# A dense gate matrix built once from fp32 one-hot rows, half of it spooled to DRAM, and gathered rows summed in two accumulators

## The chip, the cores and the metric

The kernel runs on one core of a Trainium2 chip. The metric is the time of one execution on the device, in microseconds (us). The core has five engines that run their own instruction streams and meet at semaphores: PE (TensorE, matrix products into PSUM), DVE (VectorE), ACT (ScalarE), POOL (GpSimd, which here issues the indirect gathers) and SP (SyncE, which here only issues DMAs). Sixteen DMA engines move the data of all queues.

## The reference

A decoder block on 512 tokens of width 1024 in fp32: a mixer (sliding-window attention and a gated MLP side by side), and then the part that this change concerns, a PEER feed-forward with 16384 experts of one neuron each. For each token and each of 8 heads the 16 best pairs of two sub-keys (128 x 128) are chosen; expert number = first key x 128 + second key, and the gates are a softmax over the 16 scores:

```python
def block(args):
    xb, eb, gb = args
    u = jnp.take(expert_down, eb, axis=0)
    a = jax.nn.gelu(jnp.einsum('tkd,td->tk', u, xb), approximate=False)
    w = jnp.take(expert_up, eb, axis=0)
    return jnp.einsum('tk,tkd->td', gb * a, w)
```

## The kernel before, in words

The 512 tokens are four blocks of 128. Up to about 510 us the mixer, the queries and the key scores of all tokens run. After that the experts' tables are applied in two ways at once.

Tokens 0 to 255 (`DT` = 256, the dense half) go through all 16384 experts: 128 tiles of 128 experts each. One tile has one first key i, and its 128 experts are the 128 second keys j. SP loads 0.5 MB of `down_tiles` and 0.5 MB of `up` per tile into rings of four (lines 513 to 520). PE multiplies (`tile_products`, 16 instructions into `mm`), ACT applies Gelu (`tile_activations`), DVE multiplies by the tile's column of the gate matrix (`tile_weights`), and PE adds weights times `up` into four PSUM banks (`tile_sums`). PE takes the products of tile t + 2 ahead of the sums of tile t. The down load of tile n + 1 is issued behind the up load of tile n, which waits for the sums of tile n - 4.

Tokens 256 to 511 (two blocks, `GATHER_B`) gather their chosen rows: in each of 16 units (a block and a head) POOL gathers 16 rows of `down` and 16 rows of `up` per token, 0.5 MB per gather, into rings of four. DVE forms dot products of four rows (`dot_products`), ACT applies Gelu, and DVE adds four scaled rows to the accumulator `acc[:, 0]` (`weighted_rows`); a unit has four such parts and eight dense tiles, two per part, and between them DVE finds the best keys of the next unit. In `weighted_rows` each addition waits for the one before it.

The gate matrix of the dense half, with 128 second keys on the partitions and 256 tokens x 128 first keys along them, would be 128 KB a partition. `gate_mat` holds half of that, two quarters of 32 first keys. A quarter is built in 32 batches of eight tokens (`BATCH`, `BATCHES`): DVE makes one-hot rows of the first key times the gate, the gate split into three bf16 parts (`first_key_rows`), and some one-hot rows of the second key; ACT makes the other rows of the second key out of a Square and a Relu (`second_key_rows`); PE multiplies them, 24 bf16 products of 32 columns (`gate_products`); ACT copies the result into `gate_mat` (`store_gates`). Quarter 0 is built alone, from 516 to 600 us, before the experts start. Quarters 1 to 3 are built inside units 0 to 11, one batch (`gate_step`) per tile, each a quarter ahead of its use; units 12 to 15 build nothing. All orders are written out by hand; each engine runs its own list in order, in rolled loops.

Of the kernel before, what the change touches and what calls it, by code (L numbers as in the profile page):

```python
# [30 lines left out]
P = 128  # L31
# [22 lines left out]
BATCH = 8  # L54
SHARE = 5
BATCHES = DT // BATCH
assert BATCHES == QUNITS * TILES_UNIT
TRING = 4
# [110 lines left out]
def hybrid_block(nc, x, cols, c_row, rows, w_ada, w_in, w_s, b_s, sinks, w_out, w_query, keys, down, up,  # L169
                 down_tiles, cos_tab, sin_tab, masks, ident_in, iota_in, out):  # L170
    MM, TR = matmul_uses(), transpose_uses()
    x1_dram = nc.dram_tensor("x1_kept", (NB, P, D), F32, kind="Internal").ap()
    with ExitStack() as ctx:
# [43 lines left out]

        hot_j = at_keys(BATCH * P).bitcast(BF16).rearrange("p (r t j) -> p r t j", r=2, t=BATCH)
        hot_i = at_keys(3 * BATCH * QT).bitcast(BF16).rearrange("p (r a t i) -> p r a t i", r=2, a=3, t=BATCH)
        first_hot = at_keys(BATCH * QT // 2).bitcast(BF16).rearrange("p (t i) -> p t i", t=BATCH)  # L220
        gate_rest = at_keys(DT)
        gate_parts = at_keys(3 * DT // 2).bitcast(BF16).rearrange("p (a t) -> p a t", a=3)
        far = at_keys(BATCH * P // 2).bitcast(BF16)
        key_now = at_keys(2 * BATCH).rearrange("p (r t) -> p r t", r=2)
        one = at_keys(1)
        x1_dense = W[:, 2816:2816 + DENSE_B * D].rearrange("p (b n) -> p b n", b=DENSE_B)
        gate_mat = W[:, 6144:6144 + DT * 2 * QT].rearrange("p (t i) -> p t i", t=DT)
# [59 lines left out]
        zeros = weights[:, TRING - 1, 0:P]  # L287
        diag2 = weights.rearrange("p r t -> p (r t)")[:, 0:4 * P]
# [106 lines left out]
        key_now_ready = sem("key_now_ready")  # L395
        zeros_ready = sem("zeros_ready")
        far_ready = sem("far_ready")
        hot_i_ready = sem("hot_i_ready")
        hot_j_ready = sem("hot_j_ready")
        gate_full = sem("gate_full")  # L400
        gate_stored = sem("gate_stored")
        act_full = sem("act_full")
# [45 lines left out]
        def _(sp):  # L448
# [64 lines left out]
            with sp.Fori(0, TILES // TRING, 1) as i:  # L513
                for r in range(TRING):
                    n = i * TRING + r
                    sp.wait_ge(act_full, n + 1)
                    sp.dma_start(tile_down[r], down_tiles[bass.ds(n, 1)].rearrange("o p k n -> (o p) k n")
                                 ).then_inc(tile_down_in[r], 16)
                    sp.wait_ge(tile_done, n + 1)
                    sp.dma_start(tile_up[r], up[bass.ds(n * P, P), :]).then_inc(tile_up_in[r], 16)  # L520

            sp.wait_ge(gate_full, 2 + QUARTERS * BATCHES)
# [62 lines left out]
        def _(act):  # L585
# [153 lines left out]
            def second_key_rows(n, side, tokens):  # L739


                act.wait_ge(key_now_ready, n + 1)

                act.wait_ge(hot_j_ready, n + 1)
                for t in range(tokens):
                    last = nc.scalar.activation(far[:, t * P:(t + 1) * P], iota[:], ACT.Square,  # L746
                                                bias=key_now[:, side, t:t + 1], scale=-1.0)
                last.then_inc(far_ready, 1)
                act.wait_ge(far_ready, n + 1)
                nc.scalar.activation(hot_j[:, side, 0:tokens].rearrange("p t j -> p (t j)"), far[:, 0:tokens * P],  # L750
                                     ACT.Relu, bias=one, scale=-1.0).then_inc(hot_j_ready, 1)

            def store_gates(n, side, quarter, t0):

                act.wait_ge(gate_full, n + 3)
                nc.scalar.activation(
                    gate_mat[:, bass.ds(t0, BATCH), quarter % 2 * QT:(quarter % 2 + 1) * QT],
                    tr[:, side, 0:BATCH * QT].rearrange("p (t i) -> p t i", t=BATCH), ACT.Copy
                ).then_inc(gate_stored, 1)
# [852 lines left out]
```

## Time and profile before

| | |
|---|---|
| median of three runs | 1789.01 us (1783.87 to 1791.07) |
| profiled execution | 1792.98 us |
| its span | 1791.2 us |
| DVE busy | 1361.5 us (76%) |
| PE busy | 1416.9 us (79%) |
| ACT busy | 668.5 us (37%) |
| POOL busy | 633.7 us (35%) |
| DMA moved | 469.61 MB, mean 262 GB/s |

Busy time is time in which an instruction of the engine ran; waits are not in it. The span has three stages: the mixer and the scores up to about 510 us, the first quarter of gates from 516 to 600 us, and the experts from 612 to 1771 us. A share of the whole span therefore says little on any one stage.

### The profile page before, as it was taken

What the parts mean: (1) busy time and instruction counts of PE and PEld (TensorE: products, weight loads), DVE (VectorE), ACT (ScalarE), POOL (GpSimd) and SP (SyncE); (2) the same over time, 40 slices, a digit from 0 to 9 for tenths busy, and PEclk for the clock granted to TensorE, in tenths of its full rate; (3) what the DMA queues carried; (4) which work ended last, traced back from release to release, by engine and by line L of the source; (5) the groups of instructions that cost most, each with busy time, mean ns of one, the idle gap of its engine ahead of it and who ended that gap; (6) DMA issues with size and microseconds to landing.
All of it is one profiled execution on the core that took longest, in us unless ns stands there. A gap on an engine that the chain in (4) does not pass through costs nothing.

```text
span 1791.2 us, 26582 instructions
## 1 busy us (share of the span) xinstructions
PE 1416.9 (79%) x7646; PEld 933.4 (52%) x7646; DVE 1361.5 (76%) x2900; ACT 668.5 (37%) x1721; POOL 633.7 (35%) x553
## 2 busy tenths in 40 slices
PE   1678696789933699888888888888888888988984
PEld 0345445458822465555555555555555555555652
DVE  4683333787877588888989889888898987877866
ACT  2012312221159545445454454545445543011011
POOL 0000000000020155365553645546555365555562
PEclk9888898889965699999999999998999999999997
DMA  9950021014340198898988989889898898989985
GB/s 365 352 211 0 12 95 59 1 60 141 106 189 0 35 357 326 310 384 303 364 325 304 386 304 367 333 313 361 304 371 333 315 369 314 409 353 363 410 348 234
DMA packets 131837, 469.61 MB, mean 262 GB/s; under 512 B 14528, under 2 KB 16320, under 8 KB 131648
## 3 DMA queue, kind: packets, MB, share of 16 engines
q0 software_dynamic: 73728, 268.47, 39.1%
q1 hardware_dynamic: 57040, 196.74, 29.0%
q10 hardware_dynamic: 1008, 3.67, 0.5%
q8 instruction: 28, 0.46, 0.1%
q14 instruction: 33, 0.27, 0.0%
HBM read 464.63 MB, written 4.19 MB: 262 GB/s over the span
## 4 chain that ended last, share of the span: by engine, by line
DVE 39%; PE 16%; issue 14%; DMA 13%; DVEq 8%; ACT 5%; POOL 3%; SPq 1%; ACTq 0%; POOLq 0%
DVE x_sb L1219 10%; DMA work<-in_down,staged 10%; DVE work L1206 8%; PE mm L1337 6%; DVE W L1186 5%; DVEq L1185 4%; PE mm L1432 4%; PE mm L1385 3%; ACT W L746 2%; DVE wring L867 2%; DVE W L1181 2%; POOL work L562 2%; DMA wring<-in_w_ada 1%; DMA work<-in_up,staged 1%; PE att_ps L1448 1%
## 5 line engine op out<-in xcount | busy, mean ns | idle before, releaser
L1481 PE MATMUL mm<-h2T,wring 128*128 128x256 f32 x2048 | 464.5, 380 | 11.5 <-ACT work L765 11.5
L1481 PEld LDWEIGHTS mm<-h2T,wring 128*128 128x128 f32 x2048 | 389.5, 191 | 120.3 <-issue 73.0
L746 ACT ACTIVATE W<-iota,W 128x128 bf16<-128x128 f32 x928 | 284.0, 387 | 259.6 <-DVE W L1180 259.6
L562 POOL DMA_INDIRECT work<-in_down,staged x256 | 295.9, 1156 | 237.8 <-DVE work L1206 156.9
L562 POOL DMA_INDIRECT work<-in_up,staged x256 | 300.5, 1174 | 223.7 <-DVE x_sb L1219 158.1
L1206 DVE CUSTOM_DVE_ANT_0 work<-work,x_sb 128x1024 bf16<-128x1024 f32 x256 | 303.0, 1224 | 68.3 <-DMA work<-in_down,staged 67.0
L1219 DVE SCALAR_TENSOR_TENSOR x_sb<-work,x_sb 128x1024 f32<-128x1024 f32 x256 | 329.0, 1285 | 32.0 <-DMA work<-in_up,staged 5.9
L1473 PE MATMUL tr<-W 128*128 128x32 bf16 x3072 | 99.5, 180 | 160.4 <-ACT W L750 150.4
L1473 PEld LDWEIGHTS tr<-W 128*128 128x128 bf16 x3072 | 90.8, 98 | 190.5 <-ACT W L750 172.7
L1492 PE MATMUL sc<-wring,work 128*128 128x512 f32 x256 | 146.6, 702 | 22.7 <-DVE work L1225 22.1
L787 ACT ACTIVATE work<-work 128x4 f32<-128x4 f32 x64 | 13.2, 205 | 384.4 <-DVE work L1206 384.4
L1492 PE MATMUL sc<-h2T,work 128*128 128x512 f32 x256 | 131.2, 637 | 29.1 <-DVE work L1225 29.0
L1186 DVE TENSOR_TENSOR W<-W 128x768 bf16<-128x768 bf16 x128 | 122.7, 959 | 20.5 <-issue 19.9
L750 ACT ACTIVATE W<-W 128x1024 bf16<-128x1024 bf16 (+1 forms) x128 | 136.7, 1068 | 4.2
L539 POOL TENSOR_TENSOR st<-st,halves 128x1 f32<-128x1 f32 (+1 forms) x16 | 11.1, 703 | 358.9 <-DVE st L845 319.8
L1337 PE MATMUL mm<-h2T,wring 128*128 128x256 f32 x512 | 118.3, 394 | 9.1 <-DVEq L1133 6.9
L573 POOL COPY staged<-W 128x16 uint32 x16 | 19.2, 1202 | 285.5 <-DVE x_sb L1219 174.9
L1337 PEld LDWEIGHTS mm<-h2T,wring 128*128 128x128 f32 x512 | 100.7, 198 | 25.3 <-DVEq L1133 7.9
L1385 PE MATMUL mm<-W,work 128*128 128x512 f32 (+1 forms) x256 | 103.6, 567 | 4.9 <-DMA W<-in_w_in 3.6
L1225 DVE TENSOR_TENSOR work<-work,W 128x256 f32<-128x256 f32 x128 | 76.8, 600 | 35.3 <-issue 23.4
L1317 PE MATMUL tr<-ident,work 128*128 128x128 f32 x176 | 31.8, 338 | 68.4 <-DMA work<-in_rows 36.2
L1492 PEld LDWEIGHTS sc<-wring,work 128*128 128x128 f32 x256 | 49.1, 211 | 64.8 <-issue 36.6
(208 smaller groups left out, 1619.3 us busy)
## 6 DMA issues: line engine op xcount, KB each, us to landing
wring<-in_down_tiles SPq DMA_DIRECT2D x128, 512.0 KB, 8.2
wring<-in_up SPq DMA_DIRECT2D x64, 512.0 KB, 6.7
h2T<-in_up SPq DMA_DIRECT2D x64, 512.0 KB, 5.1
wring<-in_w_ada SPq DMA_DIRECT2D x48, 512.0 KB, 6.4
wring<-in_w_query SPq DMA_DIRECT2D x32, 512.0 KB, 3.3
W<-in_w_in SPq DMA_DIRECT2D x3, 2048.0 KB, 17.3
W<-in_w_out SPq DMA_DIRECT2D x1, 4096.0 KB, 15.5
work<-in_down,staged POOLq DMA_INDIRECT x256, 8.5
```

What stands on the lines that cost most here:

```text
L562: nc.gpsimd.indirect_dma_start(ring[:, r % RING], None, table, bass.IndirectOffsetOnAxis(ap=staged[:, side, r:r + 1], axis=0),).then_inc(a ...
L746: last = nc.scalar.activation(far[:, t * P:(t + 1) * P], iota[:], ACT.Square, bias=key_now[:, side, t:t + 1], scale=-1.0)
L750: nc.scalar.activation(hot_j[:, side, 0:tokens].rearrange("p t j -> p (t j)"), far[:, 0:tokens * P], ACT.Relu, bias=one, scale=-1.0).then_ ...
L1186: V.tensor_tensor(hot_i[:, side], first_hot.unsqueeze(1).broadcast_to([P, 3, BATCH, QT]), gate_parts[:, :, bass.ds(t0, BATCH)].unsqueeze(3 ...
L1206: V.tensor_tensor_reduce(out=dot_junk[:, r % 2], in0=down_ring[:, r], in1=h2[:, b], scale=1.0, scalar=0.0, op0=ALU.mult, op1=ALU.add, accu ...
L1219: V.scalar_tensor_tensor(acc[:, 0], up_ring[:, r], coef[:, part, r:r + 1], acc[:, 0], ALU.mult, ALU.add).then_inc(up_free, 1)
L1225: V.tensor_tensor(weights[:, t % TRING], weights[:, t % TRING], gate_mat[:, :, bass.ds(i * TILES_UNIT + (q % 2 * QT + t), 1)].rearrange("p ...
L1337: last = T.matmul(mm[:, bank, 0:2 * P], w[:, k], h2T[:, half, k], start=(k == 0), stop=(k == KD - 1))
L1385: last = T.matmul(mm[:, bank, 0:n], actT[:, k], win_sb[:, k, first:first + n], start=(k == 0), stop=(k == KD - 1))
L1473: last = T.matmul(tr[:, side, t * QT:(t + 1) * QT], hot_j[:, side, t], hot_i[:, side, part, t], start=(part == 0), stop=(part == 2))
L1481: last = T.matmul(mm[:, bank, 0:DT], tile_down[slot][:, k], h2T[:, 0, k], start=(k == 0), stop=(k == KD - 1))
L1492: last = T.matmul(y_bank[b][half], weights[:, slot, b * P:(b + 1) * P], tile_up[slot][:, half * 512:(half + 1) * 512], start=False, stop=F ...
```

## The change

The whole gate matrix is built before the experts start, in 64 batches of four tokens, each for all 128 first keys. DVE makes both one-hot rows in fp32, per token one is_equal over 128 columns and one is_equal times the gate, with the token's keys and gate as operands per partition (`hot_rows`); ACT makes no rows any more and the split into three parts is gone. PE takes one fp32 product of 128 x 128 x 128 per token. ACT copies quarters 0 and 1 into `gate_mat` and quarters 2 and 3 into a stage of 8 tokens (two stages), which ACT sends to DRAM, `gates_kept`, in 32 stores of 256 KB (`spool`, `spool_gates`). SP reads quarter 2 back into the place of quarter 0 once its last column is used, and quarter 3 into the place of quarter 1, between the tile loads. The units carry no `gate_step`. In `weighted_rows` the even rows go to `acc[:, 0]` and the odd ones to `acc_odd`, each addition waits for the one before the last, and the two sums are added at the end of a block.

```diff
-BATCH = 8
-SHARE = 5
+BATCH = 4
...
+SPOOL_T = 2 * BATCH
+SPOOLS = DT // SPOOL_T
...
+    gates_dram = nc.dram_tensor("gates_kept", (2, P, DT, QT), F32, kind="Internal").ap()
...
-            with sp.Fori(0, TILES // TRING, 1) as i:
-                for r in range(TRING):
-                    n = i * TRING + r
...
+            for q in range(QUARTERS):
+                with sp.Fori(q * QT // TRING, (q + 1) * QT // TRING, 1) as i:
+                    for r in range(TRING):
+                        tile_loads(i * TRING + r, r)
+                if q < 2:
+                    if q == 0:
+                        for side in range(2):
+                            sp.wait_ge(gate_spooled[side], 16 * (SPOOLS // 2))
+                    sp.wait_ge(weights_ready, (q + 1) * QT)
+                    sp.dma_start(gate_mat[:, q].rearrange("p t i -> p (t i)"),
+                                 gates_dram[q].rearrange("p t i -> p (t i)")).then_inc(gate_back[q], 16)
...
-            def second_key_rows(n, side, tokens):
...
+            def store_gates(n, side, t0):
 
                 act.wait_ge(gate_full, n + 3)
...
+                rows_ = tr[:, side].rearrange("p (t q i) -> p q t i", t=BATCH, q=QUARTERS)
+                nc.scalar.activation(gate_mat[:, :, bass.ds(t0, BATCH), :], rows_[:, 0:2], ACT.Copy)
+                return rows_[:, 2:4]
+
+            def spool(m, side):
+
+                act.wait_ge(gate_stored, 2 + 2 * (m + 1))
+                act.dma_start(gates_dram[:, :, bass.ds(m * SPOOL_T, SPOOL_T), :].rearrange("q p t i -> p q (t i)"),
+                              gate_stage[:, side].rearrange("p q t i -> p q (t i)")
+                              ).then_inc(gate_spooled[side], 16)
+
+            def spool_gates(m, side):
+
+                for j in range(2):
+                    rows_ = store_gates(m * 2 + j, j, m * SPOOL_T + j * BATCH)
+                    nc.scalar.activation(gate_stage[:, side, :, j * BATCH:(j + 1) * BATCH, :], rows_,
+                                         ACT.Copy).then_inc(gate_stored, 1)
...
+            spool_gates(0, 0)
+            spool_gates(1, 1)
+            spool(0, 0)
+            with act.Fori(1, SPOOLS // 2, 1) as i:
                 for side in range(2):
...
+                    act.wait_ge(gate_spooled[side], i * 16)
+                    spool_gates(i * 2 + side, side)
+                    spool(i * 2 + (side - 1), 1 - side)
+            spool(SPOOLS - 1, 1)
...
-            def split_gates():
...
-            def first_key_rows(n, side, quarter, t0, share):
...
+            def hot_rows(i, r):
+
+                V.tensor_copy(key_now[:, r], picked[:, :, bass.ds(i * (8 * BATCH) + r * (4 * BATCH), 4 * BATCH)])
+                dve.drain()
+                for m in range(4):
+                    side = m % 2
+                    dve.wait_ge(gate_full, i * 8 + (4 * r + m + 1))
+                    for t in range(BATCH):
+                        at_ = m * BATCH + t
+                        V.tensor_scalar(hot_j[:, side, t], iota[:], key_now[:, r, 1, at_:at_ + 1], None, ALU.is_equal)
+                        last = V.tensor_scalar(hot_i[:, side, t], iota[:], key_now[:, r, 0, at_:at_ + 1],
+                                               key_now[:, r, 2, at_:at_ + 1], ALU.is_equal, ALU.mult)
+                    last.then_inc(hot_ready, 1)
...
-                    dve.wait_ge(up_free, unit * TOPK + (part + 1) * RING + r)
-                    V.scalar_tensor_tensor(acc[:, 0], up_ring[:, r], coef[:, part, r:r + 1], acc[:, 0],
+                    dve.wait_ge(up_free, unit * TOPK + (part + 1) * RING + r - 1)
+                    total = acc_odd if r % 2 else acc[:, 0]
+                    V.scalar_tensor_tensor(total, up_ring[:, r], coef[:, part, r:r + 1], total,
...
-                gate_step(q, i, 2 * part)
...
                 for t in range(BATCH):
-                    for part in range(3):
-                        last = T.matmul(tr[:, side, t * QT:(t + 1) * QT], hot_j[:, side, t], hot_i[:, side, part, t],
-                                        start=(part == 0), stop=(part == 2))
+                    last = T.matmul(tr[:, side, t * P:(t + 1) * P], hot_j[:, side, t], hot_i[:, side, t],
+                                    start=True, stop=True)
```

What this does to the lists of the engines shows at three places. ACT while the gates are built, one batch before (Square into `far`, Relu into `hot_j`, copy out of `tr`; all names but `tr` and `iota` are pieces of `W`):

```order
L746 ACTIVATE W<-iota,W 128x128 [waits hot_j_ready,key_now_ready]
L746 ACTIVATE W<-iota,W 128x128 x4
L750 ACTIVATE W<-W 128x640 [waits far_ready]
L755 REGISTER_ALU
L756 ISA [waits gate_full]
L756 ACTIVATE W<-tr 128x8x32
```

ACT at the same place now, one stage of two batches (`work` is the stage, `gates_kept` the DRAM copy):

```order
L750 ISA [waits gate_spooled0]
L752 ISA [waits gate_full]
L752 ACTIVATE W<-tr 128x2x128
L766 ACTIVATE work<-tr 128x2x128
L750 REGISTER_ALU
L752 ISA [waits gate_full]
L752 ACTIVATE W<-tr 128x2x128
L766 ACTIVATE work<-tr 128x2x128
L757 REGISTER_ALU
L758 ISA [waits gate_stored]
L758 DMA gates_kept<-work 128x2x256
L750 ISA [waits gate_spooled1]
```

The rows are gone, four copies and a store stand there, and the store is followed at once by a wait for the landing of the very stage that it sends.

DVE at the start of a unit's first part, before (`W` holds the gates' pieces, `work` the weights):

```order
L1180 ISA [waits gate_full]
L1180 COPY W<-W 128x8
L1181 ISA
L1181 TENSOR_TENSOR W<-iota,W 128x256
L1186 ISA
L1186 TENSOR_TENSOR W<-W 128x768
L1224 REGISTER_ALU
L1225 ISA [waits tile_gelu]
L1225 TENSOR_TENSOR work<-work,W 128x256
```

DVE at the same place now:

```order
L1196 ISA [waits tile_gelu]
L1196 TENSOR_TENSOR work<-work,W 128x256
L1174 ISA
L1175 ISA [waits down_in0]
L1176 ISA work<-work,x_sb 128x1024 [waits down_free]
```

The three gate operations are gone; the weights and the dot products follow one another.

SP at the end of the tile loads' loop, before:

```order
L520 ISA [waits tile_done]
L520 DMA h2T<-in_up 128x1024
L513 REGISTER_ALU
L513 COMPARE_AND_BRANCH
L524 DMA W<-x_kept 128x1024 [waits gate_full]
```

SP at the end of the first quarter's tile loads now (`W` is the half of `gate_mat` that was used up):

```order
L518 ISA [waits tile_done]
L518 DMA h2T<-in_up 128x1024
L521 REGISTER_ALU
L521 COMPARE_AND_BRANCH
L529 DMA W<-gates_kept 128x8192 [waits weights_ready,gate_spooled1,gate_spooled0]
L521 UNCONDITIONAL_BRANCH
L521 ISA
L515 ISA [waits act_full]
L515 DMA wring<-in_down_tiles 128x1024
```

A load of 4 MB with a wait of its own stands between the up load of tile 31 and the down load of tile 32; the same stands between tiles 63 and 64.

## Rows read from the trace of the kernel before

**Rows 1.** The page: the chain that ended last, share of the span by engine.

```profile
DVE 39%; PE 16%; issue 14%; DMA 13%; DVEq 8%; ACT 5%; POOL 3%; SPq 1%; ACTq 0%; POOLq 0%
```

**Rows 2.** Stretches: length, busy us (instructions) of each engine, PE clock, DMA share, GB/s.

```profile
core 0: us, PE busy (x) PEld busy (x) DVE busy (x) ACT busy (x) POOL busy (x), PEclk, DMA share, GB/s
516.00:600.00 84.00, 26.29 (x769) 23.06 (x769) 64.25 (x130) 81.85 (x223) 6.36 (x6) 0.50 0.13 50
...
1357.00:1430.50 73.50, 64.90 (x386) 42.14 (x385) 64.51 (x123) 36.87 (x99) 38.27 (x33) 0.95 0.90 342
...
1573.30:1639.50 66.20, 57.99 (x193) 36.66 (x192) 52.79 (x99) 6.47 (x16) 36.91 (x33) 0.97 0.96 378
```

**Rows 3.** POOL in order of time: start, us; the copy that opens units 1, 8, 9, 12, 15.

```profile
683.49 1.27 POOL L573 COPY staged<-W 128x16 uint32 x1 [12.47 <-DVE x_sb L1219]
...
1203.35 1.27 POOL L573 COPY staged<-W 128x16 uint32 x1 [11.57 <-DVE x_sb L1219]
...
1281.55 1.27 POOL L573 COPY staged<-W 128x16 uint32 x1 [12.06 <-DVE x_sb L1219]
...
1505.44 1.27 POOL L573 COPY staged<-W 128x16 uint32 x1 [12.06 <-DVE x_sb L1219]
...
1706.87 1.27 POOL L573 COPY staged<-W 128x16 uint32 x1 [10.86 <-DVE x_sb L1219]
```

**Rows 4.** Row additions: groups (count, busy us, mean ns, idle before), and chain (start, us).

```profile
L1219 DVE SCALAR_TENSOR_TENSOR x_sb<-work,x_sb 128x1024 f32<-128x1024 f32 x256 | 329.0, 1285 | 32.0 <-DMA work<-in_up,staged 5.9 <-issue 3.4
...
626.20 1.30 DVE x_sb L1219
627.59 1.30 DVE x_sb L1219
```

**Rows 5.** Groups by line and shape; a row of DVE's timeline; a piece of the chain.

```profile
L756 ACT ACTIVATE W<-tr 128x256 f32 x118 | 43.2, 366 | 17.0 <-PE tr L1473 17.0
L1180 DVE COPY W<-W 128x8 f32 x120 | 20.4, 170 | 20.2 <-issue 19.5 <-DVE x_sb L1263 0.7
L1139 DVE COPY work<-tr 128x512 f32<-128x512 f32 x8 | 5.5, 692 | 48.1 <-PE tr L1317 48.0
L853 DVE TENSOR_SCALAR work<-tr,mod 128x128 f32<-128x128 f32 x16 | 5.5, 404 | 8.1 <-PE tr L1317 7.9
L853 DVE TENSOR_SCALAR work<-tr,col 128x128 f32<-128x128 f32 x16 | 4.5, 345 | 1.0 <-PE tr L1317 0.9
L1238 DVE COPY W<-work 128x256 f32 x14 | 4.1, 294 | 2.5 <-issue 2.5
...
142.38 1.36 DVE L853 TENSOR_SCALAR work<-tr,mod 128x128 f32<-128x128 f32 x4
...
480.72 2.05 PE mm L1343 x16
```

**Rows 6.** Timeline: the split's start, the first gate batch, the last gate products.

```profile
512.99 0.06 DVE L1040 MEMSET W<- 128x1 f32 x1 [0.18 <-DVE W L1005]
...
515.96 0.17 DVE L1180 COPY W<-W 128x8 f32 x1 [0.37 <-issue]
...
599.21 0.82 PE L1473 MATMUL tr<-W 128*128 128x32 bf16 x24 [1.76 <-ACT W L750]
```

**Rows 7.** DMA issues: target<-source, engine, count, KB each, median us to landing.

```profile
W<-in_w_out SPq DMA_DIRECT2D x1, 4096.0 KB, 15.5
...
x_kept<-x_sb ACTq DMA_DIRECT2D x4, 512.0 KB, 2.6
...
out<-x_sb ACTq DMA_DIRECT2D x2, 512.0 KB, 4.7
```

**Rows 8.** DVE's timeline: weights of a unit's eighth tile, and the next unit's second.

```profile
1637.25 0.60 DVE L1225 TENSOR_TENSOR work<-work,W 128x256 f32<-128x256 f32 x1
...
1656.65 0.59 DVE L1225 TENSOR_TENSOR work<-work,W 128x256 f32<-128x256 f32 x1
```

**Rows 9.** PE's timeline: the first sums of two tiles, the second after a gap.

```profile
1645.28 1.98 PE L1492 MATMUL sc<-wring,work 128*128 128x512 f32 x4 [0.22 <-DVE work L1225]
...
1657.29 3.78 PE L1492 MATMUL sc<-wring,work 128*128 128x512 f32 x4 [4.86 <-DVE work L1225]
```

More of the change, by code:

```diff
@@ L394, in hybrid_block @@
         chosen_ready = sem("chosen_ready")
-        key_now_ready = sem("key_now_ready")
         zeros_ready = sem("zeros_ready")
-        far_ready = sem("far_ready")
-        hot_i_ready = sem("hot_i_ready")
-        hot_j_ready = sem("hot_j_ready")
+        hot_ready = sem("hot_ready")
         gate_full = sem("gate_full")
         gate_stored = sem("gate_stored")
+        gate_spooled = [sem(f"gate_spooled{r}") for r in range(2)]
+        gate_back = [sem(f"gate_back{r}") for r in range(2)]
         act_full = sem("act_full")
@@ L1000, in transposed_gates @@
             def transposed_gates():
-                for n, (target, width) in enumerate(((chosen, 4 * P), (gates_d, 2 * P))):
+                for n, (target, width) in enumerate(((picked[:, 0:2].rearrange("p a t -> p (a t)"), 4 * P),
+                                                     (picked[:, 2], 2 * P))):
                     bank, turn = TR["onehot", n]
@@ L1039, in _ @@
                     transposed_gates()
-                    link(V.memset(one, 1.0))
-                    split_gates()
                 elif stage == "T":
@@ L1231, in experts @@
                 for part in range(PARTS):
-                    gate_step(q, i, 2 * part)
                     tile_weights(q, i, 2 * part)
                     dot_products(unit, q // 2, part)
-                    gate_step(q, i, 2 * part + 1)
                     if more and part == 1:
@@ L1250, in experts @@
                     gate_values(unit + 1)
-            with dve.Fori(0, BATCHES // 4, 1) as i:
-                for m in range(4):
-                    first_key_rows(i * 4 + m, m % 2, 0, i * (4 * BATCH) + m * BATCH, SHARE)
+            with dve.Fori(0, BATCHES // 8, 1) as i:
+                for r in range(2):
+                    hot_rows(i, r)
             dve.wait_ge(gain2_in, 16)
@@ L1262, in _ @@
             for b in range(GATHER_B):
+                V.memset(acc_odd, 0.0)
                 link(V.memset(acc[:, 0], 0.0))
@@ L1265, in _ @@
                 for q in (2 * b, 2 * b + 1):
-                    dve.wait_ge(gate_stored, 2 + (q + 1) * BATCHES)
+                    if q == 0:
+                        dve.wait_ge(gate_stored, 2 + BATCHES)
+                        for side in range(2):
+                            dve.wait_ge(gate_spooled[side], 16 * (SPOOLS // 2))
+                    elif q >= 2:
+                        dve.wait_ge(gate_back[q - 2], 16)
                     with dve.Fori(0, QUNITS - q % 2, 1) as i:
```

96 lines of the change are left out of this document (17 added, 79 removed).

## The prediction

> **What bounds the kernel now.** I read the engine totals and the chain first, then busy time in chosen stretches, then single instructions at two places. Over the whole span no engine is full, and the chain is mixed, with VectorE (DVE) the largest part [rows 1]; so the change has to be priced stage by stage. Three stretches of the program matter. From 516 to 600 us the gate matrix of the first quarter is built: ScalarE (ACT) is busy 81.85 of 84 us, DMA is nearly idle, and TensorE (PE) has a granted clock of 0.50, that is 1.2 GHz [rows 2]. Then come 16 units of eight tiles and sixteen gathered rows. In units 0 to 11 a slice of the gate matrix is built beside the experts; DVE is busy 64.51 of 73.5 us there and the DMA share is 0.90. Units 12 to 15 build no gates: DVE is busy 52.79 of 66.2 us and the DMA share is 0.96, at 378 GB/s [rows 2]. The starts of the units on GpSimd (POOL) [rows 3] give the pace: (1505.44 - 683.49) = 821.95 us for eleven units, of which 78.20 us are the one with the turn from block 0 to block 1; the other ten take 74.4 us each. The last three whole units take (1706.87 - 1505.44)/3 = 67.1 us. So the trace already holds the loop as the changed kernel runs it, and the bound there is close to the DMA engines: one unit moves 8 tiles of 1.05 MB and 32 gathers of 0.524 MB, 25.2 MB, and at a share of 1.00 the rate would be 378/0.96 = 393 GB/s, or 64.0 us a unit.
>
> **The change part by part.**
>
> (1) Units 0 to 11 lose their gate steps, eight a unit, each of three DVE operations, ten ACT operations and 24 short matmuls. All that follows is read from units 12 to 15: 74.4 - 67.1 = 7.2 us each, 12 x 7.2 = **-87 us**. DVE loses 64.51 - 52.79 = 11.7 us of work for it, so only 0.6 us comes back for each us of DVE; the rest turns into waiting for gathered rows. Bounds: -80 (the first unit starts with full rings, it may gain nothing) and -92.
>
> (2) Two accumulators. Row additions now start 1.39 us apart [rows 4], one of them lasting 1.285 us; each waits for the one before. With the wait moved back by one they can overlap as four TENSOR_SCALARs do, which last 404 ns and start 0.32 us apart (1.36 us for all four) [rows 5]: 1.285 - 0.08 = 1.20 us. 16 x 0.19 = 3.0 us of DVE a unit. The return fell to 0.6 already while the DMA share rose from 0.90 to 0.96, and I take half of that here: 0.9 us, 16 x 0.9 = **-14 us**. Bounds 0 (DMA alone decides) and -46 (all 3.0 us come back, down to the 64.0 us floor). The extra memset at the turn and the two additions at the end of each block lie on the path: about 4 us, **+4**.
>
> (3) The gate matrix is built once, for all four quarters: 64 batches of four tokens in place of 32 batches of eight for one quarter. Before, the stretch goes from 515.96 to 600.03 us [rows 6], 84 us. Three loops, each two-deep, now run side by side; I price two batches of each, since every second batch sends a store.
> DVE: eight tokens with one is_equal and one is_equal-multiply of 128 fp32 columns each. The nearest rows are TENSOR_SCALARs of the same 128 columns out of PSUM, 345 ns with one column operand and 404 ns with two [rows 5]. Here the source is in SBUF. Copies inside SBUF cost 170 ns for 8 columns and 294 ns for 256 [rows 5], 0.5 ns a column, against some 1.04 ns out of PSUM (512 columns in 692 ns, less the same 170); I take half off, 128 x 0.5: 64 ns less, 281 and 340 ns, or 201 + 260 ns with the overlap of 80. Eight tokens: 3.7 us, with the key copy and its drain 3.9 us. Upper bound, at the PSUM rows: 8 x 0.585 + 0.25 = 4.9 us.
> PE: a 128x128x128 fp32 product is two instructions; sixteen take 2.05 us at the full clock [rows 5], 0.26 us a product: eight products 2.1 us, and 4.1 us at 1.2 GHz, which the stretch has now.
> ACT: four copies out of PSUM at 366 ns [rows 5], then the store of 256 KB. The order of ACT shows the store of one stage behind the copies of the next, and right behind the store the wait for its landing, since the next copies need that stage. So each ring of two batches holds the whole round trip. Stores issued by ACT landed in 2.6 us (512 KB, otherwise idle DMA) [rows 7]; here half the bytes move in rows of 1 KB. I keep 2.6; lower bound 2.6 - 0.26 MB/393 GB/s = 1.9 us, upper bound the other ACT stores, 4.7 us at the median beside gathers [rows 7]. Ring: 4 x 0.366 + 2.6 + 0.2 for the waits = 4.3 us.
> ACT's ring is the longest: 32 x 4.3 = 138 us, and 3 us to fill. Splitting the gates into three bf16 parts goes (512.99 to 515.96, -3 us) [rows 6]. 138 + 3 - 84 - 3 = **+54 us**. Lower bound, the DVE loop alone: 125 us, +41. Upper bounds: 157 us with DVE at PSUM rates (+73) or 32 x 6.4 = 205 us at a 4.7 us landing (+121).
> On the store's price the Trainium skill, page "DMA: Bandwidth & Descriptors", section "Anatomy of one DMA", puts some 2.0 us of every DMA down to fixed costs, most of it the receipt of the write: by it 256 KB take about 2.6 us (an estimate), and half the bytes save less than half. Its "Rules for kernel authors" say to issue early and wait late; ACT here waits at once, against that rule. The 512 KB row, 2.6 us, is already below the 3.2 us of the page's fit.
>
> (4) Quarters 2 and 3 come back from DRAM, 4.19 MB each, issued by SyncE (SP) between tile loads. The bytes alone cost 4.19/393 = 10.7 us each, as DMA is nearly full. Besides, SP waits for the 32nd weights of the quarter before it issues the load, and the next tile's weights (tile 32) stand behind it in the queue. PE takes tile n+2's products before tile n's sums, so it stops at tile 30. Today the eighth tile's weights of a unit and the second tile's of the next stand 1656.65 - 1637.25 = 19.4 us apart [rows 8], since DVE waits for new gathers there. Then: 1 us to issue, 12 us for 4.7 MB alone or 18 with gathers beside it, 3.6 us of products (double where the clock has fallen, as after the 4.86 us gap: 3.78 for 1.98 us [rows 9]), 1 us of Gelu and weights, 5.2 us of dot products: 23 to 32 us, 4 to 13 us more than today. Between this and bytes plus the idle time of DMA while SP waits (10.7 + 7), I take **15 us each, +30**. Bounds 8 and 35 each.
>
> Sum: -87 - 14 + 4 + 54 + 30 = -13 us. The profiled execution took 1792.98 us and so would become 1780; it lies 4 us above the median of the runs, 1789.0. Against the median I forecast **1776 us**, 0.7% faster. A measurement of this kernel tells about 0.5% (9 us) from no change.
>
> **The rivals.** (a) Slower: the store's round trip is the whole price of the gate stretch. Each 0.1 us of landing costs 3.2 us; from a landing of 2.6 + 13/32 = 3.0 us on the kernel is no faster, at 4.7 us it is 1776 + 67 = 1843. For it: 256 rows of 1 KB and a wait right behind the issue. Against it: all four stores beside idle DMA landed in 2.6 us at twice the size. (b) The reload stops PE and DVE for 35 us each: 1776 + 40 = 1816. For it: gathers fill the DMA engines when the load starts, and 4 MB took 15.5 us beside other loads once [rows 7]. Against it: the stop falls on a place where DVE waits for gathers anyway. (c) Cheaper: the accumulators give 2.9 us a unit and the reloads 8 us each: 1776 - 32 - 14 = 1730; half of it 1753. For it: the idle time of DVE before rows falls with every us that the chain of a unit loses. Against it: a DMA share of 0.96. (d) DVE gets no double rate for fp32: ring 4.9 us, 1776 + 19 = 1795, no change. The Trainium skill, page "VectorE: DVE Perf Modes", section "The perf-mode tier table", gives fp32 tensor_scalar in SBUF twice the rate that PSUM allows; by that rule (d) falls, and no TENSOR_SCALAR of this trace shows it.
>
> **How the numbers follow.** Forecast (1762 to 1792) 0.45, of it 0.30 faster and 0.15 the same; (a) 0.17, of it 0.05 the same; (b) 0.10, of it 0.02 the same; (c) 0.20, faster; (d) 0.08, of it 0.05 the same. Faster 0.50, same 0.27, slower 0.23. The range is 1742 to 1815: outside lie the far half of (a), the deep end of (c) and the top of (b), about 0.18.
>
> **What would show it.** After: a gate stretch of some 141 us in which ACT's idle time ends by landings of stores (2.6 us), not by TensorE; TENSOR_SCALARs of 281 and 340 ns; units of some 66 us with a DMA share of 0.96; row additions 1.2 us apart; two gaps on PE near tiles 30 and 62, with a 4 MB load in front. The forecast is wrong if ring or reload miss by more than a third, or if units stay above 70 us.

## The result and the profile after

| | before | after |
|---|---|---|
| median | 1788.28 us (1783.87 to 1791.07) | 1736.28 us (1731.94 to 1743.96) |
| ratio, 95% interval | | 0.9716 [0.967, 0.9763] |
| profiled execution, its span | 1792.98, 1791.2 us | 1732.0, 1730.0 us |
| DVE busy | 1361.5 us | 1271.2 us |

The kernel became 2.8% faster. The prediction said 1776 us, 1742 to 1815: the direction was right, but the gain is 52 us where 13 were forecast, and the time lies below the range. Below, only the rows that answer to those of before are shown.

The chain that ended last, share of the span by engine, answers to [rows 1]. DMA has gone from 13% to 24% and DVE from 39% to 26%:

```profile
DVE 26%; DMA 24%; PE 18%; issue 18%; POOL 7%; DVEq 3%; ACT 2%; SPq 2%; POOLq 0%; ACTq 0%
```

Three stretches, with the columns of [rows 2]: the building of the gate matrix, the unit that the first reload falls into, and about one ordinary unit:

```profile
511.00:640.00 129.00, 82.27 (x514) 69.91 (x514) 120.93 (x531) 41.72 (x128) 7.58 (x8) 0.92 0.29 104
...
900.50:978.30 77.80, 63.85 (x214) 42.80 (x215) 51.87 (x99) 8.29 (x18) 37.79 (x33) 0.87 1.00 403
1250.60:1316.60 66.00, 60.54 (x201) 38.95 (x200) 52.08 (x99) 6.40 (x17) 37.58 (x33) 0.95 0.97 381
```

In the building stretch the full engine is now DVE (120.93 of 129 us), where it was ACT (81.85 of 84 us), and PE's granted clock is 0.92, where it was 0.50: PE was busy 26.29 of 84 us before, and is 82.27 of 129 now. An ordinary unit has the DVE work of units 12 to 15 of before, 52 us, at a DMA share of 0.97 and more.

POOL in order of time, the copies that open units 1, 4, 5 and 15, answer to [rows 3]:

```profile
709.63 1.08 POOL L582 COPY staged<-W 128x16 uint32 x1 [10.52 <-DVE x_sb L1190]
...
900.50 1.08 POOL L582 COPY staged<-W 128x16 uint32 x1 [7.14 <-DVE x_sb L1190]
978.31 1.08 POOL L582 COPY staged<-W 128x16 uint32 x1 [10.56 <-DVE x_sb L1190]
...
1644.99 1.08 POOL L582 COPY staged<-W 128x16 uint32 x1 [7.15 <-DVE x_sb L1190]
```

Of the fourteen intervals, unit 4 with the first reload takes 77.8 us, unit 8 with the turn and the second reload 80.6, and the other twelve 64.7 on average, where before units 1 to 11 took 74.4 (78.2 the one with the turn) and units 12 to 14 67.1.

The groups of the building stretch, by line and shape (count, busy us, mean ns, idle before):

```profile
L1167 DVE TENSOR_SCALAR W<-iota,W 128x128 f32<-128x128 f32 x256 | 87.2, 341 | 0.0
L1447 PE MATMUL tr<-W 128*128 128x128 f32 x512 | 81.4, 309 | 55.2 <-DVE W L1167 51.9 <-ACT work L766 3.3
L1166 DVE TENSOR_SCALAR W<-iota,W 128x128 f32<-128x128 f32 x256 | 71.6, 280 | 6.5 <-PE tr L1447 4.1 <-issue 2.4
...
L752 ACT ACTIVATE W<-tr 128x256 f32 x60 | 23.0, 384 | 78.9 <-DMA gates_kept<-work 59.1 <-PE tr L1447 19.7
```

DVE hardly ever waits (6.5 us), and PE waits for DVE (51.9 us), hardly for ACT (3.3 us). ACT's idle time does end with landings of its own stores, as forecast, but this says only which of ACT's own conditions came last; experiment 5 asks whether it costs anything. DVE's timeline shows the row additions 1.20 us apart, where [rows 4] had 1.39:

```profile
660.24 1.28 DVE L1190 SCALAR_TENSOR_TENSOR x_sb<-work,x_sb 128x1024 f32<-128x1024 f32 x1
661.44 1.28 DVE L1190 SCALAR_TENSOR_TENSOR W<-work,W 128x1024 f32<-128x1024 f32 x1
```

The DMA issues (target<-source, KB, median us to landing):

```profile
gates_kept<-work ACTq DMA_DIRECT2D x32, 256.0 KB, 2.2
W<-gates_kept SPq DMA_DIRECT2D x2, 4096.0 KB, 12.9
```

The first reload, in the timelines of SP, then PE, then DVE. The load goes out 0.67 us after the start of the 32nd weights, five tile loads follow behind it within 3 us (the first is shown), PE finds the next tile's data 23.43 us late and restarts at half the speed (6.65 us for products that take 3.62 ten us later):

```profile
898.89 0.34 SPq L529 DMA_DIRECT2D W<-gates_kept  x1
899.57 0.33 SPq L515 DMA_DIRECT2D wring<-in_down_tiles  x1
```

```profile
914.45 6.65 PE L1455 MATMUL mm<-h2T,wring 128*128 128x256 f32 x16 [23.43 <-DMA wring<-in_down_tiles]
...
924.37 3.62 PE L1455 MATMUL mm<-h2T,wring 128*128 128x256 f32 x16
```

```profile
898.22 0.59 DVE L1196 TENSOR_TENSOR work<-work,W 128x256 f32<-128x256 f32 x1
...
923.01 0.60 DVE L1196 TENSOR_TENSOR work<-work,W 128x256 f32<-128x256 f32 x1 [18.63 <-ACT work L773]
...
928.62 0.61 DVE L1196 TENSOR_TENSOR work<-work,W 128x256 f32<-128x256 f32 x1 [0.42 <-ACT work L773]
```

From the 32nd weights to the second tile after them: 928.62 - 898.22 = 30.4 us, within the 23 to 32 forecast, against 19.4 at [rows 8].

### The profile page after: what moved, and what is told of

The parts are those of the page before. It is cut to its first block, busy times and chain, and to the rows that moved or that the text cites. A ratio compares the mean times of both kernels' runs of the same rounds, so it can differ in the third digit from the quotient of the medians.

```text
span 1730.0 us, 19612 instructions
## 1 busy us (share of the span) xinstructions
PE 1386.5 (80%) x5086; PEld 920.0 (53%) x5086; DVE 1271.2 (73%) x3009; ACT 265.8 (15%) x665; POOL 636.5 (37%) x553
## 4 chain that ended last, share of the span: by engine, by line
DVE 26%; DMA 24%; PE 18%; issue 18%; POOL 7%; DVEq 3%; ACT 2%; SPq 2%; POOLq 0%; ACTq 0%
DMA work<-in_down,staged 19%; PE mm L1313 6%; POOL work L571 5%; DVE work L1176 5%; PE mm L1408 4%; PE mm L1361 3%; DVE W L1167 3%; DVE W L1166 2%; DMA wring<-in_w_ada 2%; DMA wring<-in_down_tiles 2%; DVE wring L861 2%; DVE x_sb L1190 1%; PE mm L1455 1%; PE att_ps L1424 1%; DVE W L1190 1%
## 5 line engine op out<-in xcount | busy, mean ns | idle before, releaser
L571 POOL DMA_INDIRECT work<-in_down,staged x256 | 291.0, 1137 | 267.7 <-DVE work L1176 186.2
L571 POOL DMA_INDIRECT work<-in_up,staged x256 | 311.1, 1215 | 172.7 <-DVE x_sb L1190 96.8
L1466 PE MATMUL sc<-h2T,work 128*128 128x512 f32 x256 | 139.3, 671 | 64.0 <-DVE work L1196 63.9
L1190 DVE SCALAR_TENSOR_TENSOR x_sb<-work,x_sb 128x1024 f32<-128x1024 f32 x128 | 164.3, 1284 | 23.0 <-DMA work<-in_up,staged 14.8
L1190 DVE SCALAR_TENSOR_TENSOR W<-work,W 128x1024 f32<-128x1024 f32 x128 | 163.9, 1281 | 14.8 <-DMA work<-in_up,staged 14.8
L1466 PE MATMUL sc<-wring,work 128*128 128x512 f32 x256 | 125.8, 615 | 27.6 <-DVE work L1196 27.6
L1447 PE MATMUL tr<-W 128*128 128x128 f32 x512 | 81.4, 309 | 55.2 <-DVE W L1167 51.9
L1466 PEld LDWEIGHTS sc<-h2T,work 128*128 128x128 f32 x256 | 50.5, 208 | 114.2 <-DVE work L1196 76.8
L1447 PEld LDWEIGHTS tr<-W 128*128 128x128 f32 x512 | 69.6, 212 | 67.0 <-DVE W L1167 66.8
L1167 DVE TENSOR_SCALAR W<-iota,W 128x128 f32<-128x128 f32 x256 | 87.2, 341 | 0.0
## 6 DMA issues: line engine op xcount, KB each, us to landing
W<-gates_kept SPq DMA_DIRECT2D x2, 4096.0 KB, 12.9
```

The costliest lines, as they stand in the source:

```text
L571: nc.gpsimd.indirect_dma_start(ring[:, r % RING], None, table, bass.IndirectOffsetOnAxis(ap=staged[:, side, r:r + 1], axis=0),).then_inc(a ...
L1167: last = V.tensor_scalar(hot_i[:, side, t], iota[:], key_now[:, r, 0, at_:at_ + 1], key_now[:, r, 2, at_:at_ + 1], ALU.is_equal, ALU.mult)
L1190: V.scalar_tensor_tensor(total, up_ring[:, r], coef[:, part, r:r + 1], total, ALU.mult, ALU.add).then_inc(up_free, 1)
L1447: last = T.matmul(tr[:, side, t * P:(t + 1) * P], hot_j[:, side, t], hot_i[:, side, t], start=True, stop=True)
L1466: last = T.matmul(y_bank[b][half], weights[:, slot, b * P:(b + 1) * P], tile_up[slot][:, half * 512:(half + 1) * 512], start=False, stop=F ...
```

## The experiments

Every ratio is to the kernel before, run beside it on the same chip (1783 to 1785 us there). The changed kernel's ratio, 0.9716, is worth 1733 us on that scale.

**1. One accumulator in the changed kernel.** Term 2 alone, without its +4: the memset and the closing additions stay in.

```diff
-                    dve.wait_ge(up_free, unit * TOPK + (part + 1) * RING + r - 1)
-                    total = acc_odd if r % 2 else acc[:, 0]
+                    dve.wait_ge(up_free, unit * TOPK + (part + 1) * RING + r)
+                    total = acc[:, 0]
```

> The changed kernel with one accumulator again (each row addition waits for the one before it). Chain theory: a unit is one chain through its sixteen row additions, so nearly all of the 3.0 us of DVE a unit count: units go from 64.7 back to 67.1 us, 16 x 2.4 = 38 us, time 1766 to 1778. Queue theory (as predicted): DMA sets the pace, at most 0.9 us a unit: units of 65.6 us or less, time below 1752.

Measured: 1743.6 us, 0.9772 [0.974, 0.9804]. The second accumulator gives some 10 us (the two intervals overlap; the fourteen intervals between units, 10.5 us longer in all, say the same), so it does not hold the missing gain. With one accumulator too the twelve ordinary units take 65.8 us on average, the last six 64.3 to 66.0; the pace is faster than 67.1 for another reason.

**2. Two accumulators in the kernel before.** (Room for the second was made among dead tiles.)

```diff
-                    dve.wait_ge(up_free, unit * TOPK + (part + 1) * RING + r)
-                    V.scalar_tensor_tensor(acc[:, 0], up_ring[:, r], coef[:, part, r:r + 1], acc[:, 0],
+                    dve.wait_ge(up_free, unit * TOPK + (part + 1) * RING + r - 1)
+                    total = acc_odd if r % 2 else acc[:, 0]
+                    V.scalar_tensor_tensor(total, up_ring[:, r], coef[:, part, r:r + 1], total,
...
+                V.tensor_tensor(acc[:, 0], acc[:, 0], acc_odd, ALU.add)
```

> The kernel before with two accumulators and nothing else of the change. Chain theory: units 12 to 15 fall from 67.1 to about 64.7 us, units 0 to 11 from 74.4 by 2.4 to 3 us; 35 to 45 us in all, time 1743 to 1753. Queue theory: units 12 to 15 stay above 66 us; in units 0 to 11 the DMA share is 0.90 and 0.6 of 3.0 us may come back, 12 x 1.8 + 4 x 0.5 = 24 us at most, time 1764 or more.

Measured: 1755.07 us, 0.9853 [0.9824, 0.9882], 28 us less. In the profiles a unit with gate steps falls from 74.4 to 71.5 us and a unit without from 67.1 to 64.3, so nearly all of DVE's 3.0 us a unit seems to come back. But the profiled execution of before took 1793 us, 10 more than the median beside this experiment, and 16 x 2.8 = 45 us are more than the 28 that the medians show, or 1.8 us a unit with the extra memset and additions in it. How much of the 3.0 us comes back is therefore known only to lie between these two. The time also lies between the ranges of the two theories. The same edit is worth 28 us in one kernel and 10 in the other. Its stretches (a unit with gate steps, one without; the columns of [rows 2]):

```profile
1341.00:1413.20 72.20, 63.98 (x386) 41.84 (x385) 63.82 (x123) 36.72 (x96) 36.76 (x35) 0.97 0.90 352
1602.00:1666.60 64.60, 57.65 (x193) 36.83 (x192) 52.30 (x99) 6.52 (x17) 39.48 (x34) 0.97 0.99 392
```

The DMA share before the edit does not tell the two cases apart by itself. Units 12 to 14 of the kernel before ran at 0.95 to 0.96 and gained as much as those at 0.90; units 9 to 14 of the changed kernel with one accumulator (experiment 1) ran at 0.97 to 1.00, and there the edit gave less.

**3. The loads back issued by ACT at the start of a quarter,** so that no tile load stands behind them in SP's queue. SP's lines go, and ACT issues the same load where quarters 1 and 2 begin.

```diff
-                    sp.wait_ge(weights_ready, (q + 1) * QT)
-                    sp.dma_start(gate_mat[:, q].rearrange("p t i -> p (t i)"),
-                                 gates_dram[q].rearrange("p t i -> p (t i)")).then_inc(gate_back[q], 16)
...
+                            act.dma_start(gate_mat[:, q - 1].rearrange("p t i -> p (t i)"),
+                                          gates_dram[q - 1].rearrange("p t i -> p (t i)")
+                                          ).then_inc(gate_back[q - 1], 16)
```

> The changed kernel with the two 4 MB loads issued by ACT at the start of the quarter, behind the wait for the quarter's last weights that ACT has there anyway, and not by SP between the tile loads. If the cost of a reload (13 us) is mostly the place in SP's queue (the down load of tile 32 behind it): the 23 us gap of PE goes, the unit after the quarter takes 70 us or less, 12 to 20 us faster than the changed kernel, 1716 to 1724. If it is the bytes on a full DMA (10.7 us each): the unit still takes 75 us or more, less than 6 us faster, 1730 or more.

Measured: 1726.17 us, 0.9681 [0.9649, 0.9714], 7 us less than the changed kernel. The intervals overlap, but the two units with a load take 73.5 and 78.1 us, where they took 77.8 and 80.6, also 7 us less in all. PE's longest stop in the first of them was 23.43 us, on a tile load; it is now 11.26 us, on DVE's weights:

```profile
927.56 3.78 PE L1466 MATMUL sc<-wring,work 128*128 128x512 f32 x4 [11.26 <-DVE work L1196]
```

**4. No loads back.** SP's load and DVE's wait for it are taken out; quarters 2 and 3 multiply by the gates of quarters 0 and 1.

```diff
-                    sp.dma_start(gate_mat[:, q].rearrange("p t i -> p (t i)"),
-                                 gates_dram[q].rearrange("p t i -> p (t i)")).then_inc(gate_back[q], 16)
...
-                    elif q >= 2:
-                        dve.wait_ge(gate_back[q - 2], 16)
```

> The changed kernel without the two loads from DRAM and their waits (quarters 2 and 3 are weighted with the gates of quarters 0 and 1: that part is left out). Prices both reloads whole: 25 us by the two long units of the trace (77.8 and 80.6 against 64.7, less 4 for the turn of blocks), time 1711. By the prediction's term 30 us, 1706; by the bytes alone 21 us, 1715.

Measured: 1710.15 us, 0.959 [0.9564, 0.9617]: both loads together cost 1733 - 1710 = 23 us. The units show the same: 77.8 and 80.6 become 65.9 and 70.2, 22.3 us in all. By experiment 3 some 7 of the 23 us belong to the place in SP's queue; 16, or 8 a load, stay when ACT issues it, less than the 10.7 us that the prediction took for the bytes alone.

**5. No stores and no loads back.** Does the ring of ACT's stores pace the building? Quarters 2 and 3 multiply by the gates of quarters 0 and 1, as in experiment 4.

```diff
-                act.dma_start(gates_dram[:, :, bass.ds(m * SPOOL_T, SPOOL_T), :].rearrange("q p t i -> p q (t i)"),
-                              gate_stage[:, side].rearrange("p q t i -> p q (t i)")
-                              ).then_inc(gate_spooled[side], 16)
+                act.sem_inc(gate_spooled[side], 16)
```

> The changed kernel without the 32 stores of staged gates and without the two loads back (quarters 2 and 3 leave the multiplication by their gates out). It asks what paces the building stretch, 127 us in the changed kernel against 141 forecast. Theory: VectorE paces it (1.81 us a batch of four tokens, 64 batches), so ScalarE's second buffer coming free earlier changes little: the stretch stays at 121 to 127 us (a stop of some 6 us beside the first gathers may go), and the time is that of the run without loads back, 1702 to 1711 us. Rival, the store ring of the prediction: with a ring of 3.8 us for two batches that loses its 2.2 us landing, the stretch falls to what ScalarE and TensorE need, but VectorE's 116 us still bound it, so at most 10 us. Third, if the 8 MB of stores delay the first gathers: also the first unit is shorter, by up to 8 MB at 390 GB/s = 21 us.

Measured: 1703.89 us, 0.9539 [0.9509, 0.957]. Groups of the stretch 511 to 640 us:

```profile
L1158 DVE TENSOR_SCALAR W<-iota,W 128x128 f32<-128x128 f32 x256 | 87.7, 343 | 0.0
L1436 PE MATMUL tr<-W 128*128 128x128 f32 x512 | 82.9, 314 | 51.3 <-DVE W L1158 51.1
...
L745 ACT ACTIVATE W<-tr 128x256 f32 x60 | 23.0, 383 | 76.1 <-PE tr L1436 76.1
```

ACT's 59 us of waiting for landings turned into waiting for PE, and PE waits for DVE's rows. From the first key copy to the last gate products the stretch went from 127.3 to 124.9 us. So the store ring costs 2.4 us in that stretch, and one place accounts for it: in the changed kernel a single store stopped ACT for 5.76 us, while the first gathers ran, and DVE then stood for 2.87 us until PE had taken its rows. (The whole time is 6 us below experiment 4's, with intervals that overlap; nothing here shows where the rest comes from.)

```profile
520.77 0.44 ACTq L758 DMA_DIRECT2D gates_kept<-work  x1
...
527.18 0.38 ACT L752 ACTIVATE W<-tr 128x256 f32 x1 [5.76 <-DMA gates_kept<-work]
```

```profile
530.06 0.29 DVE L1166 TENSOR_SCALAR W<-iota,W 128x128 f32<-128x128 f32 x1 [2.87 <-PE tr L1447]
```

**6. One comparison for four tokens.**

```diff
+                    V.tensor_tensor(hot_j[:, side], iota[:].unsqueeze(1).broadcast_to([P, BATCH, P]),
+                                    key_now[:, r, 1, m * BATCH:(m + 1) * BATCH].unsqueeze(2)
+                                    .broadcast_to([P, BATCH, P]), ALU.is_equal)
                     for t in range(BATCH):
-                        V.tensor_scalar(hot_j[:, side, t], iota[:], key_now[:, r, 1, at_:at_ + 1], None, ALU.is_equal)
```

> The changed kernel with the four single-token key comparisons of a batch (TENSOR_SCALAR 128x128, 280 ns each, started some 200 ns apart) written as one TENSOR_TENSOR over four tokens (128x512, some 0.7 us). Theory, VectorE paces the building stretch: a batch falls from 1.81 us to about 1.6 to 1.75 us, so the stretch falls by 4 to 13 us, and the time by as much, to 1720 to 1730 us, unless ScalarE's store ring (2.2 us landing and two copies, 3.3 to 3.6 us for two batches) comes to be the bound first. Rival, the store ring is the bound already: no change, 1733 us within 3.

Measured: 1722.53 us, 0.9642 [0.9611, 0.9673]. The stretch went from 127.3 to 117.5 us: DVE's work on the rows does set it. Groups of 511 to 640 us:

```profile
L1449 PE MATMUL tr<-W 128*128 128x128 f32 x512 | 77.8, 299 | 49.0 <-DVE W L1169 32.1 <-ACT work L766 16.8
...
L1164 DVE TENSOR_TENSOR W<-iota,W 128x512 f32<-128x512 f32 x64 | 44.0, 687 | 8.4 <-PE tr L1449 6.1 <-issue 2.4
```

PE now waits 16.8 us for ACT (3.3 in the changed kernel) and 32.1 for DVE: ACT's ring has come close to DVE's.

**7. Experiments 3 and 6 together.**

> Both edits together: the loads back issued by ScalarE at the start of the quarter before (1726 us alone) and the one comparison for four tokens. If they act in different places, as theory has it, the gains add: 1713 to 1723 us. If a shorter stretch only moves the gathers of the first units into the stores, or the transfers bound all, the second adds nothing: 1726 us.

Measured: 1715.0 us, 0.9606 [0.9575, 0.9637]. That is 18 us below the changed kernel's 1733, where the two gains alone were 7 and 10: they add up. This version is faster than both kernels.

**8. The kernel before without gate steps in units 0 to 11,** one accumulator: term 1 by itself. The condition on DVE is shown; PE and ACT have the like.

```diff
-                if q < QUARTERS - 1:
+                if q < 0:
...
-                                gate_mat[:, :, bass.ds(i * TILES_UNIT + (q % 2 * QT + t), 1)]
+                                gate_mat[:, :, bass.ds(i * TILES_UNIT + t, 1)]
```

> The kernel before with the gate steps of units 0 to 11 left out on TensorE, VectorE and ScalarE (quarters 1 to 3 multiply by the gates of quarter 0), one accumulator. It measures term 1 of the prediction by itself. If the units without gate steps run as units 12 to 15 of before did (67.1 us), units 0 to 11 give back 87 us: 1783 - 87 = 1696 us. If they run as in the changed kernel with one accumulator (65.8 us), it is 1783 - 12 x 8.6 = 1680 us, units 12 to 15 then also nearer 65 us and the first unit some 10 us shorter: about 1670 us.

Measured: 1676.65 us, 0.9415 [0.9369, 0.9462], 106 us less. The copies that open units 1, 12 and 15:

```profile
675.16 1.27 POOL L573 COPY staged<-W 128x16 uint32 x1 [10.77 <-DVE x_sb L1218]
...
1396.07 1.27 POOL L573 COPY staged<-W 128x16 uint32 x1 [8.30 <-DVE x_sb L1218]
...
1590.13 1.27 POOL L573 COPY staged<-W 128x16 uint32 x1 [8.30 <-DVE x_sb L1218]
```

Units 12 to 14, whose code is untouched, take (1590.13 - 1396.07)/3 = 64.7 us, not 67.1. Units 1 to 11 take 720.91 us where they took 821.95, 9.2 us less each. These unit times come from profiled executions, and that of before was 10 us above the median here: with the first and the last unit the two profiles lie 117 us apart, the medians 106.

**9. The kernel before once more,** unchanged, for a second profile.

> The kernel before, unchanged, for a second profile. The prediction took the pace of a unit without gate steps from units 12 to 15 of the first profile (67.1 us each), and the kernel before without gate steps ran all its units at 65.2. If 67.1 belongs to the way the kernel before runs (its streams still out of step from the gate units), the second profile shows 66.5 to 67.5 for the intervals of units 12 to 15 again. If it belongs to that one execution, which took 1793 us where the median of others is 1783, it shows 64.5 to 66, and units 0 to 11 near 74.

Measured: 1791.63 us. Units 12 to 14 take (1706.40 - 1505.95)/3 = 66.8 us again:

```profile
1505.95 1.27 POOL L573 COPY staged<-W 128x16 uint32 x1 [12.05 <-DVE x_sb L1219]
...
1706.40 1.27 POOL L573 COPY staged<-W 128x16 uint32 x1 [9.39 <-DVE x_sb L1219]
```

So 67 us was not an accident of one execution. But both profiled executions of this kernel were slower than every other one beside them (here 1783 to 1788 us), so what its units take in a faster one is not shown.

**10. Experiments 2 and 8 together.** The accumulators with no gate steps beside them.

> The kernel before with the gate steps of units 0 to 11 left out (quarters 1 to 3 multiply by the gates of quarter 0), and with two accumulators. Against the same with one accumulator (1676.7 us) it measures the accumulators where no gate steps stand beside them. Theory, units without gate steps are bound by the transfers (DMA share 0.97 to 0.98 with one accumulator): 4 to 14 us less, 1663 to 1673 us. Rival, the accumulators are worth as much as beside the gate steps (28 us): 1649 us.

Measured: 1671.6 us, 0.9368 [0.9342, 0.9393]. Against experiment 8 the ratio falls by 0.0047, 8 us, though the intervals overlap. Most of the 28 us of experiment 2 needs the gate steps, beside a unit or ahead of it. Read the other way, leaving out the gate steps is worth 106 us with one accumulator and 1755 - 1672 = 83 us with two (104 and 87 by the ratios).

**11 and 12. Gate steps in units 0 to 3 only, and in units 8 to 11 only,** in the kernel before. Where does the slower pace of units 12 to 15 come from? The condition for units 0 to 3 is shown; for units 8 to 11 it is `q == 2`, and PE and ACT have the like.

```diff
-                if q < QUARTERS - 1:
+                if q == 0:
```

> The kernel before with gate steps in units 0 to 3 only (every quarter multiplies by the gates of quarter 0). It asks why units 12 to 15 of the kernel before take 67 us each, where the same units take 64.8 when no unit before them had gate steps. If the slower pace is a pattern of the streams that stays once the gate units have set it, units 4 to 15 all run at 66.5 to 67.5, and the time is 1677 + 4 x 8.6 + 12 x 2 = 1735 us. If it fades within a few units, units 4 to 6 may take 67 and units 8 to 15 take 64.5 to 65.5: 1711 to 1717 us.

> The kernel before with gate steps in units 8 to 11 only (every quarter multiplies by the gates of quarter 0). If units after gate units are slower whatever went before those, units 0 to 7 run at 65, units 8 to 11 at 74, units 12 to 15 at 66.5 to 67.5, and the time is 1677 + 4 x 8.6 + 4 x 2 = 1719 us. If it takes all twelve gate units to set the slower pattern, units 12 to 15 run at 64.5 to 65.5: 1711 us.

Measured: 1718.94 and 1719.25 us. In experiment 12 the copies that open units 12 and 15:

```profile
1433.56 1.27 POOL L573 COPY staged<-W 128x16 uint32 x1 [12.19 <-DVE x_sb L1219]
...
1634.27 1.27 POOL L573 COPY staged<-W 128x16 uint32 x1 [10.34 <-DVE x_sb L1219]
```

(1634.27 - 1433.56)/3 = 66.9 us, though units 1 to 7 of the same execution, ahead of any gate step, take 65.4 on average: four gate units are enough to set the slower pace. (Single units of 66.8 to 66.9 us also occur ahead of any gate step, unit 7 here and unit 5 in experiment 8; three in a row do not.) In experiment 11, the copies that open units 4 and 8:

```profile
905.74 1.27 POOL L573 COPY staged<-W 128x16 uint32 x1 [12.19 <-DVE x_sb L1219]
...
1171.81 1.27 POOL L573 COPY staged<-W 128x16 uint32 x1 [10.67 <-DVE x_sb L1219]
```

(1171.81 - 905.74)/4 = 66.5 us behind the gate units (65.6 in experiment 8), the fourth of them 67.1; but units 9 to 14, behind the turn, take 64.8, as in experiment 8. So the pace neither fades within four units nor stays for good: here it was gone behind the turn. That the turn ended it, and not the number of units, is not shown, and the 0.9 us of units 4 to 7 is small beside the spread of single units there in experiment 8 (64.1 to 66.9). The firm comparison is units 12 to 14, between two executions of 1719 us each: 64.6 us in experiment 11 and 66.9 in experiment 12. The waits of DVE for gathered rows of `down` and of `up` in unit 13 of experiment 8, and of experiment 12 (us in total, times, longest):

```profile
DVE work L1205 <- DMA work<-in_down,staged: 6.1, 6, 4.2
DVE x_sb L1218 <- DMA work<-in_up,staged: 1.8, 2, 1.1
```

```profile
DVE work L1206 <- DMA work<-in_down,staged: 8.9, 5, 5.4
DVE x_sb L1219 <- DMA work<-in_up,staged: 0.8, 2, 0.6
```

Behind gate units DVE waits 2.8 us longer for rows of `down`, with one stop of 5.4 us, and 1.0 us less for rows of `up`: 1.8 us in all, and these two units are 66.50 - 64.64 = 1.9 us apart. That is the difference in pace, and units 12 and 14 show the like. With two accumulators it is not there: units 12 to 14 of experiment 2 stand behind gate units too and take 64.3 us. Which order of tile loads and gathers keeps the stop alive from unit to unit was not tried, and stays open.

## Why the prediction was wrong, step by step

On the scale of the medians: 106 us less without gate steps (experiment 8), 8 to 10 less by the accumulators (1, 10), 23 more by the loads (4). The building ends later by 638.56 - 600.03 = 38.5 us, and the first tile's weights by 654.32 - 618.35 = 36.0. Sum: -106 - 9 + 23 + 36 = -56, where -52 was measured; the intervals of the terms allow the 4 us. Against the forecast, terms 1 and 3 missed by about as much as each other, 19 and 18 us, term 4 by 7.

- **Term 1:** "All that follows is read from units 12 to 15: 74.4 - 67.1 = 7.2 us each, 12 x 7.2 = -87 us". Measured -106. The row was read rightly and it repeats (experiment 9), but the step that "the trace already holds the loop as the changed kernel runs it" failed: those units run behind gate units, and are slower than the same units with none close ahead (experiments 8, 11 and 12). Units that never had gate units before them take 65, so by the profiles units 1 to 11 give 9.2 us each and units 12 to 14 give 2.5 each, which the sum had at nothing. How the gain is shared between terms 1 and 2 depends on the order: with the accumulators first they give 28 and the gate steps 83 us (experiments 2 and 10), with the gate steps first those give 106 and the accumulators 8. The two terms together, with the +4, were forecast at -97 and measured at -114 (experiment 10).
- **Term 3:** forecast +54, and the building ended 38.5 us later. "ACT's ring is the longest: 32 x 4.3 = 138 us" failed. The parts of DVE's loop were forecast at 281 and 340 ns and measured at 280 and 341, so the loop that the prediction named as the lower bound (125 us) was the one that set the stretch (127.3 us). The ring was mis-sized by its landing, 2.6 us for 2.2, which makes it 4 x 0.38 + 2.2 + 0.2 = 3.9 us, no longer than DVE's two batches, 127.3/32 = 4.0 us: 0.4 us in one term moved the bound to another engine. Experiments 5 and 6 show it: without stores 2.4 us less, with less DVE work 9.8 less. PE's range ran from 1.2 to 2.4 GHz, and mostly the upper level was granted (0.92 on average). On the landing the Trainium skill, page "DMA: Bandwidth & Descriptors", section "Anatomy of one DMA", led to an estimate of 2.6 us for 256 KB by a fit made for DMAs that GpSimd issues. These stores were issued by ACT and landed in 2.2 us, and the measurement decides. By the Trainium skill, page "VectorE: DVE Perf Modes", section "The perf-mode tier table", rival (d) was to fall; it fell, as 280 ns beside the 345 of [rows 5] shows.
- **Term 4:** +30 forecast, 23 measured. The mechanism is as described: PE stopped for 23.43 us behind a load in SP's queue, then ran at half speed. A load cost 11 us, not 15. The DMA engines were busy from 900.5 us on (share 1.00, 403 GB/s in that unit), so the 7 us of idle DMA that the prediction added to the 10.7 did not come. By experiments 3 and 4 some 3 to 4 us of a load are its place in the queue and 8 us stay when ACT issues it. Rival (b) did not come.
- **Term 2:** -14 + 4 forecast; -10 measured without the additions at the ends (experiment 1), -8 with them (10). The size was right within the intervals. The reason given, that little comes back where the DMA share is 0.96, holds only in part: units 0.97 to 1.00 full gained little, but units 12 to 14 of before, from whose share of 0.96 the term was read, gained 2.9 us each by the profile of experiment 2. So some of the agreement is luck.
- **Rival (a)** needed a landing of 3.0 us; it was 2.2. **Rival (c)** came nearest to the time, but not for its reasons: the accumulators gave less than it asked for, and the pace of units without gate steps more.
- **The range:** terms 1, 3 and 4 were off to the same side. Each had been placed between its bounds by itself; the bounds of term 1, -80 to -92, were far too narrow, as they allowed no other pace than the one read.

## What to carry to other kernels

A stretch of the trace that already runs as the changed kernel will is a good price, but ask what ran before it: here the same units were 2 us slower behind units with extra work. Where two rings come out within 10% of each other, price the stage by both and keep the range; the one that waits visibly (ACT for its stores) need not be the one that costs. A saving of 3.0 us of DVE a unit gave 28 us beside the gate steps and 8 to 10 without them, so the order in which two edits are made decides what each seems to give: forecast them together.

## What was not expected of the hardware

- With one accumulator, identical code at identical work took 64.6 or 66.9 us a unit over three units, depending on whether the four units just before had gate steps; with two accumulators it took 64.3 behind gate steps.
- A 4 MB load issued by ACT landed in 17.6 us at the median, by SP in 12.9, and the program with the slower load was 7 us shorter: no tile load stood behind it, and PE's stop of 23.43 us became one of 11.26.
- 128x512 fp32 in one TENSOR_TENSOR took 687 ns, four TENSOR_SCALARs of 128x128 had 280 ns each; leaving those out for the one instruction shortened a batch by 9.8/64 = 0.15 us.
- PE's granted clock in the building stretch was 0.92 although PE waited there for DVE 51.9 us in all; in the stretch of before, with short matmuls and PE busy 26 of 84 us, it was 0.50.
